# Expert rows stored by token, and the last two tiles kept on chip, in a one-layer encoder with a mixture of experts

**Profiler page.** One profiled execution on the slowest core, in us unless ns is written; L12 is line 12 of the kernel. 1 busy time (PEld: TensorE's weight loads), 2 busy tenths in 40 slices (PEclk: granted clock), 3 DMA queues, 4 the chain that ended last, 5 costly groups with the idle time before them and its releaser, 6 DMA issues.

```text
span 775.8 us, 9948 instructions
## 1 busy us (share of the span) xinstructions
PE 709.9 (92%) x3694; PEld 564.7 (73%) x3694; DVE 518.1 (67%) x655; ACT 401.4 (52%) x488; POOL 172.3 (22%) x107
## 2 busy tenths in 40 slices
PE   3889999999999999999999899999999999999800
PEld 3567677777888788888888577888888888888600
DVE  2635653802545445887128799999999999999537
ACT  4432225223645636323225278777777777777323
POOL 0003233333223132359640100000011000000040
PEclk9999999999999999999998799999999999999965
DMA  9992677758415522575803599999999999994163
GB/s 314 298 284 75 183 235 241 244 161 233 123 28 207 146 82 70 202 221 201 325 0 123 187 419 378 374 405 389 393 410 393 395 405 388 388 392 168 74 230 122
DMA packets 79615, 192.22 MB, mean 248 GB/s; under 512 B 14350, under 2 KB 55574, under 8 KB 73436
## 3 DMA queue, kind: packets, MB, share of 16 engines
q1 hardware_dynamic: 72196, 169.86, 62.1%
q0 software_dynamic: 4272, 11.31, 4.0%
q10 hardware_dynamic: 3112, 10.59, 3.4%
HBM read 179.10 MB, written 16.83 MB: 253 GB/s over the span
## 4 chain that ended last, share of the span: by engine, by line
PE 67%; DVE 11%; issue 10%; ACT 5%; SPq 4%; DMA 2%; POOLq 0%; POOL 0%; DVEq 0%; ACTq 0%
PE psum L819 53%; PE psum L903 2%; ACT xbuf L1443 2%; SPq L671 2%; ACT xbuf L1451 2%; PE psum L1224 2%; PE psum L936 2%; SPq L638 2%; PE psum L1077 1%; DVE moe_low L2241 1%; PE psum L889 1%; DVE xbuf L1874 1%; DVE stat L1879 1%; DMA slot<-ada_w 1%; PE psum L1100 1%
## 5 line engine op out<-in xcount | busy, mean ns | idle before, releaser
L2354 POOL TENSOR_TENSOR low_ring<-front_ring,high_ring 128x1024 fp32r<-128x1024 f32 x49 | 119.4, 2440 | 262.1 <-ACT high_ring L1348 262.1
L1348 ACT ACTIVATE high_ring<-front_ring 128x1024 fp32r<-128x1024 f32 x51 | 53.9, 1056 | 172.7 <-PE psum L819 121.0
L2241 DVE TENSOR_TENSOR moe_low<-front_ring,half_high 128x2048 fp32r<-128x2048 f32 x48 | 109.3, 2290 | 12.5 <-ACT half_high L1532 12.2
L819 PE MATMUL psum<-h_low,high_ring 128*128 128x512 f32 x288 | 107.2, 390 | 0.0
L819 PE MATMUL psum<-half_high,xsT_low 128*128 128x512 f32 x256 | 102.1, 399 | 2.7 <-DVE moe_low L2241 1.4
L819 PE MATMUL psum<-half_high,xsT_high 128*128 128x512 f32 x256 | 100.3, 392 | 0.0
L819 PE MATMUL psum<-moe_low,xsT_high 128*128 128x512 f32 x256 | 100.2, 391 | 0.0
L1532 ACT ACTIVATE half_high<-front_ring 128x2048 fp32r<-128x2048 f32 x48 | 91.7, 1916 | 12.0 <-PE psum L819 9.8
L819 PE MATMUL psum<-h_high,low_ring 128*128 128x512 f32 x224 | 91.2, 407 | 1.2 <-DVE low_ring L1742 1.2
L819 PE MATMUL psum<-h_high,high_ring 128*128 128x512 f32 x224 | 87.4, 390 | 0.0
L2241 DVE TENSOR_TENSOR moe_low<-slots,half_high 128x2048 fp32r<-128x2048 f32 x32 | 73.1, 2287 | 1.0 <-ACT half_high L1532 0.9
(11 more groups left out here) (314 smaller groups left out, 1277.4 us busy)
## 6 DMA issues: line engine op xcount, KB each, us to landing
front_ring<-w_down SPq DMA_DIRECT2D x16, 2048.0 KB, 10.6
front_ring<-w_in SPq DMA_DIRECT2D x34, 512.0 KB, 6.1
xbuf<-ada_w SPq DMA_DIRECT2D x32, 512.0 KB, 4.4
slot<-w_gate SPq DMA_DIRECT2D x8, 2048.0 KB, 10.4
front_ring<-w_up SPq DMA_DIRECT2D x8, 2048.0 KB, 10.4
slots<-w_up SPq DMA_DIRECT2D x8, 2048.0 KB, 10.8
slots<-w_gate SPq DMA_DIRECT2D x8, 2048.0 KB, 10.2
y_rows<-inout ACTq DMA_DIRECT2D x16, 512.0 KB, 10.6
```

The source lines that it names most:

```text
L819: mm = pe.matmul(out, lhs(a, k), rhs(b, k), start=(start and k == 0 and a == 1), stop=(stop and k == count - 1 and (a, b) == (0, 0)))
L1348: act.activation(dst, src.rearrange("p (k n) -> p k n", k=KD), ACT.Copy).then_inc(high_ready, 1)
L2241: dve.tensor_tensor(low_of(slot, h), half_of(slot, h), half_high[place].bitcast(F32), ALU.subtract).then_inc(low_dve, 1)
L2354: pool.tensor_tensor(low, src, high.bitcast(F32), ALU.subtract).then_inc(low_ready, 1)
```

**Old kernel.**

| | us |
|---|---|
| device time, median of 3 runs (lowest to highest) | 776.04 (774.86 to 776.65) |
| the profiled execution: span, first to last instruction | 775.8 |
| TensorE matmuls busy in it | 709.9 (92%) |
| VectorE busy | 518.1 (67%) |
| ScalarE busy | 401.4 (52%) |
| GpSimd busy | 172.3 (22%) |

**Computes.**

```python
def hier_moe(h, rg_w, rg_b, re_w, re_b, w_gate, w_up, w_down):
    ...
    top_v, top_i = lax.top_k(e_in_grp, TOP_K)             # TOP_K = 2
    top_w = jax.nn.softmax(top_v, axis=-1) * p_grp
    eid = grp[:, None] * EXPERTS_PER_GROUP + top_i
    dense_w = jnp.sum(jax.nn.one_hot(eid, N_EXPERTS, dtype=F32) * top_w[..., None], axis=1).astype(t.dtype)
    out = jnp.zeros_like(t)
    for e in range(N_EXPERTS):                            # 16
        he = jax.nn.silu(t @ w_gate[e]) * (t @ w_up[e])
        out = out + dense_w[:, e:e + 1] * (he @ w_down[e])

def encoder_layer(...):
    ...
    h2 = rms_norm(x, norm2_g) * (1 + sc2) + sh2
    x = x + g2 * hier_moe(h2, ...)
    return x

# the output is rms_norm(encoder_layer(x, c, ...), final_norm_g)
```

**Change tried.** y_rows becomes a tensor of 2 x 512 rows, ordered by token and choice, and is zeroed whole (before, 1,024 rows at its end were). Each tile but the last two is stored by GpSimd with an indirect store that sends each valid row to its token's place; slots without a token are left out. The pairs of rows of a token tile are then one plain load from the SyncE queue. The tiles are renumbered so that the last two are always those of experts 14 and 15. These two stay on chip: their rows are scaled by the routing weight (fetched by slot from a small tensor w_rows), split into high and low parts, and multiplied with 0/1 matrices (made by GpSimd) that spread slots over tokens, all in PSUM. The last tile's second turn stands between the two halves of the down products of the tile before it. In the tail, VectorE sums the loaded pairs, multiplies the spread sums by g2 and adds both to x; GpSimd does the multiplication and addition of the loaded part for two token tiles; each output tile is stored when it is ready, the last in two halves on two queues.

```diff
-        y_rows = nc.dram_tensor("y_rows", [2 * MAX_PAIRS * P, D], F32, kind="Internal").ap()
+        y_rows = nc.dram_tensor("y_rows", [2 * TOK, D], F32, kind="Internal").ap()
+        w_rows = nc.dram_tensor("w_rows", [2 * TOK, 1], F32, kind="Internal").ap()
...
 # SyncE queue
+            for q in range(2):
+                sp.wait_ge(y_stored[q], last_pair * 16)
+            for t in range(TT):
+                sp.dma_start(pairs[t].rearrange("p (n d) -> p n d", n=2),
+                             y_rows[2 * t * P:2 * (t + 1) * P, :].rearrange("(p n) d -> p n d", n=2)
+                             ).then_inc(pair_landed[t], 16)
+            for t in range(TT):
+                r, tt = t // TPR, t % TPR
+                if t < TT - 1:
+                    sp.wait_ge(y_ready, t + 1)
+                    sp.dma_start(y_out[r][0, tt * P:(tt + 1) * P, :], xbuf[:, t, :]).then_inc(out_stored, 16)
+                else:
+                    sp.wait_ge(y_ready, TT)
+                    sp.dma_start(y_out[r][0, tt * P:(tt + 1) * P, 0:COLS], xbuf[:, t, 0:COLS]).then_inc(out_stored, 16)
...
 # TensorE
+            def spread_rows(t, tiles):
+                for c in range(2):
+                    for n in tiles:
+                        for part in range(2):
+                            mm = pe.matmul(psum[:, LAST_BANKS[t][c], :], spread[n][:, t, :],
+                                           y_parts[n][part][:, c * COLS:(c + 1) * COLS],
+                                           start=(n == 0 and part == 0), stop=(n == 1 and part == 1))
+                return mm
...
-            tile_step(last_pair * 2 + 1, 1, None, True)
+            pe.wait_ge(silu_done, last_pair * 2 + 1)
+            expand(last_pair * 2 + 1, 1, GATE, True)
+            pe.wait_ge(he_ready, last_pair * 2 + 1)
+            expand(last_pair * 2 + 1, 1, UP)
...
+            contract(last_pair * 2 + 1, 0, range(1))
+            pe.wait_ge(he_ready, last_pair * 2 + 2)
+            turn_he(1)
+            contract(last_pair * 2 + 1, 0, range(1, 2))
             pe.wait_ge(heT_ready, last_pair * 2 + 2)
-            for h in range(2):
-                ...
-                for c in range(2):
-                    mm = split_product(psum[:, 5 + c, :], ...)
+            contract_last(0)
+            pe.wait_ge(spread_ready, 2)
+            pe.wait_ge(y_high, 2)
+            pe.wait_ge(y_low, 2)
+            spread_rows(2, (0,))
+            contract_last(1)
+            spread_rows(0, (0,))
+            spread_rows(1, (0,))
+            pe.wait_ge(y_high, 4)
+            pe.wait_ge(y_low, 4)
+            for t in range(TT):
+                spread_rows(t, (1,) if t < TT - 1 else (0, 1)).then_inc(spread_full, 1)
...
 # VectorE, where the row numbers are made
-            emptied(dve.tensor_scalar(ids[:, 0:N_EXP], bank("ids", N_EXP), float(2 * TOK), None, ALU.add))
+            dve.tensor_scalar(row_ids[:, 0:LAST_EXP], bank("ids", N_EXP)[:, 0:LAST_EXP], float(2 * TOK), None, ALU.add)
+            link(dve.tensor_scalar(row_ids[:, LAST_IDS:], bank("ids", N_EXP)[:, LAST_EXP:], float(2 * TOK), None, ALU.add))
+            dve.tensor_scalar(ids[:, 0:LAST_EXP], row_ids[:, 0:LAST_EXP], 1, None, ALU.logical_shift_right)
+            emptied(dve.tensor_scalar(ids[:, LAST_IDS:], row_ids[:, LAST_IDS:], 1, None, ALU.logical_shift_right))
...
 # VectorE, tail
+            for c in range(2):
+                low_row(0, c)
+            sum_pair(0)
+            low_row(1, 0)
+            sum_pair(1)
+            low_row(1, 1)
+            sum_pair(2)
+            last_rows(0)
+            last_rows(1)
+            normalise_row(0)
+            sum_pair(3)
+            last_rows(2)
+            normalise_row(1)
+            last_rows(3)
+            normalise_row(2)
             normalise_row(TT - 1)
...
 # GpSimd
+            def store_rows(s, q):
+                pool.wait_ge(y_act, s + 1)
+                pool.wait_ge(y_dve, s + 1)
+                pool.tensor_copy(rows_now[:, q:q + 1], row_ids[:, bass.ds(s, 1)])
+                pool.drain()
+                pool.indirect_dma_start(y_rows, bass.IndirectOffsetOnAxis(ap=rows_now[:, q:q + 1], axis=0),
+                                        ybuf[:, q, :], None, bounds_check=2 * TOK - 1, oob_is_err=False
+                                        ).then_inc(y_stored[q], 16)
...
-            with pool.Fori(2, last_pair + 1) as i:
+            with pool.Fori(3, last_pair) as i:
+                store_rows(i * 2 + -5, 1)
                 fetch(i * 2, 0)
+                store_rows(i * 2 + -4, 0)
                 fetch(i * 2 + 1, 1)
-            pool.wait_ge(rows_stored, 1)
-            for t in range(TT):
-                for n in range(2):
-                    pool.indirect_dma_start(pair[2 * t + n], None, y_rows,
-                                            bass.IndirectOffsetOnAxis(ap=pos[:, n, t:t + 1], axis=0)
-                                            ).then_inc(pair_landed[2 * t + n], 16)
...
+            pool.wait_ge(gate2_landed, 16 * REQS)
+            for t in range(POOL_ROWS):
+                pool.wait_ge(pair_summed, t + 1)
+                a = pair[2 * t]
+                link(pool.tensor_tensor(a, a, g2b[:, t // TPR, :], ALU.mult))
+                pool.tensor_tensor(xbuf[:, t, :], xbuf[:, t, :], a, ALU.add).then_inc(base_ready, 1)
```

More of the change, by code:

```diff
@@ L63 @@
 MIN_PAIRS = N_EXP // 2
+MORE = 2 * MAX_PAIRS - N_EXP
+LAST_EXP = N_EXP - 2
+POOL_ROWS = 2
+LAST_IDS = 2 * MAX_PAIRS - 2
 EPS = 1e-6
@@ L402, in hybrid_layer @@
         sqjunk = hTf[:, 2304:3328]
[L404 to L407, removed]
+        pairs = [place[:, n * 2 * D:(n + 1) * 2 * D] for place in (slot3[:, :], slots45[:, 0, :]) for n in range(2)]
+        pair = [pairs[n // 2][:, n % 2 * D:(n % 2 + 1) * D] for n in range(2 * TT)]
+        row_ids = placed_over("row_ids", "mvb", 0, [P, 2 * MAX_PAIRS], U32)
+        ids = sb("ids", [P, 2 * MAX_PAIRS], U32)
         topw = mvf[:, 32:40].rearrange("p (t n) -> p t n", n=2)
@@ L413, in hybrid_layer @@
         ids_now = sb("ids_now", [P, 2], U32)
+        rows_now = sb("rows_now", [P, 2], U32)
+        no_rows = sb("no_rows", [P, 1], U32)
+        slot_w = sb("slot_w", [P, 2])
+        last_ids = sb("last_ids", [P, 2])
+        spread = [placed_over("spread0", "hng", 0, [P, TT, P])[:, :, :],
+                  placed_over("spread1", "tmp", 0, [P, TT, P])[:, :, :]]
+        y_parts = [[placed_over("y14_high", "inout", 0, [P, D])[:, :], placed_over("y14_low", "inout", D, [P, D])[:, :]],
+                   [placed_over("y15_high", "inout", 2 * D, [P, D])[:, :],
+                    placed_over("y15_low", "inout", 3 * D, [P, D])[:, :]]]
+        heT_last = [placed_over("heT_last_high", "rot_pT", 0, [P, KF, P])[:, :, :],
+                    placed_over("heT_last_low", "rot_pT", KF * P, [P, KF, P])[:, :, :]]
         hot_first = placed_over("hot_first", "mvb", D + LATE_W + 80, [P, 2, TT, N_EXP])[:, :, :, :]
@@ L499, in hybrid_layer @@
         zeros_stored = sem("zeros_stored")
-        rows_stored = sem("rows_stored")
+        top_ready = sem("top_ready")
+        w_stored = sem("w_stored")
+        slot_w_cleared = sem("slot_w_cleared")
+        slot_w_landed = sem("slot_w_landed")
+        spread_ready = sem("spread_ready")
+        y_high = sem("y_high")
+        y_low = sem("y_low")
+        y_full = sem("y_full")
+        spread_full = sem("spread_full")
+        pair_summed = sem("pair_summed")
+        base_ready = sem("base_ready")
         xs_landed = [sem(f"xs_landed{i}") for i in range(2)]
@@ L515, in hybrid_layer @@
         y_stored = [sem(f"y_stored{i}") for i in range(2)]
-        pair_landed = [sem(f"pair_landed{i}") for i in range(2 * TT)]
+        pair_landed = [sem(f"pair_landed{i}") for i in range(TT)]
         first_ready = sem("first_ready")
@@ L587, in load_last_pair @@
             eng.wait_ge(tiles_ready, 1)
-            return eng.value_load(tile_expert[0:1, 2 * MAX_PAIRS:2 * MAX_PAIRS + 1],
-                                  min_val=MIN_PAIRS - 1, max_val=MAX_PAIRS - 1)
+            more = eng.value_load(tile_expert[0:1, 2 * MAX_PAIRS:2 * MAX_PAIRS + 1],
+                                  min_val=0, max_val=MAX_PAIRS - MIN_PAIRS)
+            return more + (MIN_PAIRS - 1)
         GATE, UP, DOWN = 0, 1, 2
@@ L602, in first_count @@
             return 2 * part + h
+        LAST_BANKS = ((0, 1), (2, 3), (5, 6), (4, 7))
         def half_of(slot, h):
@@ L797, in _ @@
             tile_loads(3, 1, 3, 2)
+            sp.wait_ge(top_ready, 1)
+            sp.dma_start(w_rows.rearrange("(t p n) a -> p t (n a)", p=P, n=2),
+                         topw).then_inc(w_stored, 16)
             last_pair = load_last_pair(sp)
-            with sp.Fori(2, last_pair + 1) as i:
+            with sp.Fori(2, last_pair) as i:
                 tile_loads(i * 2, 0, expert(i * 2), expert(i * 2 + -1))
                 tile_loads(i * 2 + 1, 1, expert(i * 2 + 1), expert(i * 2))
-            e = expert(last_pair * 2 + 1)
```

(144 more changed lines are left out.)

60 lines of the change are left out of this document (23 added, 37 removed).

**Forecast.** TensorE, without a gap, was taken to bound the expert stage (DMA at 1.00), VectorE the tail: 737.5 plus 24 gives 761.5, about 3 for landing 764.5, with 0.5 us 765.0; range 761.0 to 770.0.

**After the run.** Run time went up by 1.9%.

| | before | after |
|---|---|---|
| device time, median (lowest to highest), us | 775.99 (774.86 to 776.65), 4 runs | 789.82 (787.83 to 793.87), 4 runs |
| profiled execution: span, us | 775.8 | 788.4 |
| GpSimd busy, us | 172.3 | 236.7 |

The kernel became slower by 13.8 us: the ratio to before is 1.0186, 95% interval 1.0156 to 1.0215. Faster was forecast.

A forecast was written before the change was run, and what follows sets the result against it.

The forecast's parts named there:

- the expert stage loses nothing but 0.5 us: Expert stage: products unchanged and fewer rows stored, so no change except about 0.5 us for three more small VectorE steps.
- The way in which the forecast itself said it could end slower: Expert stage: indirect store ahead of each gather, rows 1 us late in 12 tiles, loses 12 to 15 us, about 778; slower 0.04.
- the tail ends at 765 us, 11 less: Tail: last tile's turn hidden, sums started earlier and output tiles leaving early; 765 us in all, 11 less.
- the 720 forecast: Tail: stores of tiles 0 to 13 end by about 720, so plain loads of the pairs are over by about 733.
- VectorE's work after the last low row: Tail, after 737.5: two sums, four rows, three scalings and the last root with its scaling, 24 us, so 761.5.
- that work began at 735.8 and not at 737.5: Tail: tile 15's second half full at about 736, its low row made at about 737.5, VectorE's remaining work counted from there.
- the last landing: End of the tail: three output tiles have left, so the last half lands in about 3 us instead of 5.2.
- The turn of the last tile between two halves of a contraction: Tail: the last tile's turn hides behind half a contraction; before, its products waited 2.51 us for heT_low.
- The 0.5 us for the added VectorE steps: Where the row numbers are made: three more small VectorE steps, which the first gather waits for, lose about 0.5 us.

**Why the prediction was wrong.**

**The main cause.** The kernel became slower by 13.8 us because the drain (`pool.drain()`) that GpSimd has between copying row numbers and issuing an indirect transfer also waits until the indirect transfers in flight have landed (their last row written). With both drains replaced by semaphore waits, and GpSimd's loop unrolled, the kernel took 769.43 us; with the same unrolled loop and the drains in place it took 792.42 us. The drains cost 23 us, more than the whole loss.

**That the expert stage loses nothing but 0.5 us: this step failed.** The forecast counted the rows stored, which became fewer, and had no term for GpSimd, which now issues the stores. Before, GpSimd issued one indirect transfer per tile, the one before had landed long ago, and the drain took 0.9 us. The change puts a second one into the same queue of instructions, so each drain finds a transfer in flight that lands 8 to 12 us after its issue. The two waits and the work between them need 19.9 us per tile, where TensorE needs 18. The gathers then come late (TensorE waits for them for 7.5 us between 530 us and the end of the stage), and the output buffers come free late (ScalarE waits 17.2 us). The stage lost 12.5 us: 8.2 in gaps of TensorE, about 3.4 (an estimate) by the clock, granted at 0.80 to 0.86 for 5 us each time behind two of the gaps and 1.00 before the change. With the drains replaced it took 249.4 us, against 249.6 before the change. That it is a threshold was shown by replacing only the store's drain: one of 12 us per tile was left, and the kernel took 769.92 us, the same as with none.

**The way in which the forecast itself said it could end slower was near, by another mechanism.** It named an indirect store ahead of each gather, rows late by 1 us in each tile, 12 to 15 us lost in the stage, and 778 us, with a chance of 4% for any slower outcome. The place was right, and the stage lost 12.5 us; but the drain was not seen, so the match in size is luck. The time was too low by 12 us, as the tail's gain went too. The drain stood in the diff's own new function and could be read: its cost before, 0.9 us, was measured with nothing in flight, and said nothing of its cost with something in flight.

**That the tail ends at 765 us, 11 less: not reached, for the same reason, and mis-sized by 4.4 us even without it.** In the changed kernel GpSimd came out of the stage late (last gather issued at 704.37 us; 670.35 with the drains replaced). The 0/1 matrices, 15 us of its work, and the last two stores then stood in the way: the plain loads started at 744.94 us instead of the 720 forecast, and the spread products waited 8.3 us. With both drains replaced the loads started at 719.66 us, and the tail (from the last Silu to the end of the span) took 51.0 us against 58.2 before, a gain of 7.2. The term that was mis-sized is VectorE's work after the last low row: the forecast had 24 us for it (its own terms add up to 24.8), and it took 28.7, from 735.84 to 764.53 us. What was missing is VectorE's slowdown beside GpSimd: operations forecast at 1.23 us took 3.3. Without GpSimd's share of the sums the kernel took 767.94 us, 1.5 less than with it. The Trainium skill, page "SBUF — State Buffer", section "SBUF: two separate sides", says that a VectorE operation with two SBUF inputs and a GpSimd operation that reads SBUF lock one port pair against each other for a whole instruction. The traces agree: operations with two SBUF inputs took 2.3 to 3.3 us beside GpSimd's and ended 1.1 us after the one beside them, about the length of their own work, and the one that reads PSUM and one SBUF tile took 0.75 us beside it and without it.

**The span was taken for the device time.** Every timed run of the changed kernels is 1.8 to 2.3 us longer than its span (769.43 us with a span of 767.2). The profiled execution of before, with 775.8 us, was longer than those of ten other runs of the same kernel (771.0 to 774.6), so that span and median agreed by chance. This put the forecast about 2 us too low: by the same sum it should have been 767. The 4.4 us between 765 and 769.4 are then these 2.2 and the 4.7 by which VectorE's work was longer, less three smaller terms: 1.7 because that work began at 735.8 and not at 737.5 (1.4 of it because the whole stage lay earlier), 0.5 because the row numbers cost nothing, and 0.3 in the last landing.

**What held.** The turn of the last tile between two halves of a contraction removed its wait of 2.5 us, and the three output tiles stored early left the last one to land in 2.7 us after VectorE's last operation (767.2 minus 764.5), where 3 were forecast. The 0.5 us for the added VectorE steps did not show: the first gather was issued at 436.25 us, before the change at 436.28. The change without the drains is worth 6.2 us (775.58 to 769.43), less than the 11 forecast, and there is a gain.

**Left open.** Why the changed kernel enters the expert stage earlier. The third Silu started at 468.04 us before the change, and at 466.59 to 467.25 us in the five traces with it. The granted clock between 425 and 445 us was 0.69 before, 0.84 in four of the five and 0.74 in the one with 467.25; the same filler products on TensorE took 7.53 us before and 4.54 us in the changed kernel. As there is one trace of before, and it is a long one of its kind, it is not shown that the change is the cause. Also not tried was the drain with a plain transfer of GpSimd in flight; only indirect ones were seen.

**What to carry to other kernels.**

A drain on GpSimd is priced by the indirect transfers in flight when it is reached, not by what it cost in the trace at hand; where only the instruction just before has to be finished, raise a semaphore with it and wait for that. Before a second asynchronous job is put on an engine that looks idle, add up the waits of one round on that engine in program order, and compare the sum with the round of the engine that sets the pace. Work moved to GpSimd beside VectorE operations with two SBUF inputs can cost VectorE more than it takes away.

**What the runs showed of the hardware.**

- GpSimd's drain ended within 0.1 us of the landing of the indirect transfer issued before it, in the five places where both times can be read (ScalarE's release dates the landing), and in the sixth the gather followed the release by the same 0.76 us. It took 0.9 us with none in flight and 2.4 to 13.2 us in the expert stage with one or more.
- In this stage an indirect transfer of a tile's rows kept GpSimd busy for 1.0 to 3.1 us (the first store for about 6 us where the drains were in place), and its landing came 8.3 to 13.0 us after its issue, by the medians of the kernels. The Trainium skill, page "Perfetto Trace Analysis", section "DMA Instruction — SWDGE (GPSIMD)", says that the profiler's end of such an instruction is the end of descriptor generation and not of the data movement; the traces agree in that the landing comes several us after that end.
- Gathers without a drain or another instruction between them were issued with 0.3 us between them, also with others in flight (before, eight in a row from 742.89 us).
- Behind gaps of 2.3 and 1.9 us TensorE's granted clock was 0.80 to 0.86 in stretches of 5 us, with matmuls of 512 columns starting 0.43 us apart instead of 0.23; behind gaps of 1.2 us (to 561.22) and 2.1 us (to 621.45) in the same trace it stayed at 1.00.
